# Two-pass 128-row stationary operand for the split down blocks of a mixture-of-experts layer, with VectorE adding the low rows of the result

**Profiler page.** How to read it: one execution, slowest core, us unless ns; L and a number is a source line. 1 busy time by engine, 2 the same in 40 slices (tenths; PEclk the granted TensorE clock), 3 DMA queues, 4 the chain that set the end, 5 groups by cost and what they waited for, 6 DMA issues and landing times.

```text
span 1643.5 us, 23306 instructions
## 1 busy us (share of the span) xinstructions
PE 1529.0 (93%) x7054; PEld 1044.7 (64%) x7054; DVE 1150.8 (70%) x1401; ACT 1017.7 (62%) x1336; POOL 116.1 (7%) x122
## 2 busy tenths in 40 slices
PE   6999999999799579999999999999999999999982
PEld 4999999976588456555555555555555555555550
DVE  4544574442453768878878878888887887888863
ACT  4433553333343368778877877877887787787761
POOL 3000000000200000001000101100010010000010
PEclk9999999985699689999999999999999999999996
DMA  9866655520164249999999999999999999999964
GB/s 215 212 179 177 163 148 153 154 103 0 52 230 154 77 184 371 405 400 396 409 406 392 407 407 393 409 404 400 397 412 404 394 411 406 400 405 406 396 286 155
DMA packets 172793, 487.80 MB, mean 297 GB/s; under 512 B 14081, under 2 KB 112433, under 8 KB 122305
## 3 DMA queue, kind: packets, MB, share of 16 engines
q1 hardware_dynamic: 169120, 478.52, 77.3%
q0 software_dynamic: 3632, 8.76, 1.9%
HBM read 480.94 MB, written 18.87 MB: 304 GB/s over the span
## 4 chain that ended last, share of the span: by engine, by line
PE 81%; DVE 8%; ACT 6%; issue 3%; DMA 1%; SPq 0%; DVEq 0%; ACTq 0%; POOLq 0%
PE bank L1757 14%; PE bank L1735 13%; PE bank L1736 10%; PE bank L1472 6%; PE bank L1474 6%; PE bank L1473 6%; DVE lo L408 5%; PE bank L1747 4%; PE bank L1748 4%; PE bank L1749 4%; ACT yrow L880 3%; PE bank L1775 2%; ACT hi L402 2%; PE bank L1665 2%; PE bank L1667 2%
## 5 line engine op out<-in xcount | busy, mean ns | idle before, releaser
L408 DVE TENSOR_TENSOR lo<-raw,hi 128x1024 fp32r<-128x1024 f32 x636 | 734.7, 1212 | 54.4 <-ACT hi L402 54.3
L402 ACT CAST hi<-raw 128x1024 fp32r<-128x1024 f32 x636 | 625.7, 1049 | 31.6 <-PE bank L1736 27.6
L1735 PE MATMUL bank<-hi,xs 128*128 128x512 f32 x1024 | 437.4, 427 | 29.7 <-DVE lo L408 26.3
L1736 PE MATMUL bank<-lo,xs 128*128 128x512 f32 x1024 | 406.9, 397 | 0.0
L1735 PEld LDWEIGHTS bank<-hi,xs 128*128 128x128 f32 x1024 | 193.6, 189 | 169.2 <-DVE lo L408 129.3
L367 DVE TENSOR_TENSOR lo<-raw,hi 128x1024 fp32r<-128x1024 f32 x134 | 164.0, 1231 | 177.2 <-ACT hi L359 177.1
L359 ACT CAST hi<-raw 128x1024 fp32r<-128x1024 f32 x134 | 139.1, 1047 | 209.3 <-PE bank L1474 173.3
L1472 PE MATMUL bank<-uh,hi 128*128 128x272 f32 (+1 forms) x784 | 227.9, 291 | 5.7 <-DVE lo L367 2.9
L1757 PE MATMUL bank<-raw,hf 128*64 128x512 f32 x512 | 226.6, 595 | 0.0
L1474 PE MATMUL bank<-uh,lo 128*128 128x272 f32 (+1 forms) x784 | 226.4, 289 | 0.0
L1473 PE MATMUL bank<-ul,hi 128*128 128x272 f32 (+1 forms) x784 | 226.2, 289 | 0.0
(11 more groups left out here) (299 smaller groups left out, 1256.0 us busy)
## 6 DMA issues: line engine op xcount, KB each, us to landing
raw<-in_w_exp_gate_dram SPq DMA_DIRECT2D x128, 1024.0 KB, 8.3
raw<-in_w_exp_up_dram SPq DMA_DIRECT2D x128, 1024.0 KB, 6.9
raw<-in_w_exp_down_dram SPq DMA_DIRECT2D x128, 1024.0 KB, 8.3
raw<-in_w_in_dram SPq DMA_DIRECT2D x48, 1024.0 KB, 6.1
raw<-in_w_out_dram SPq DMA_DIRECT2D x16, 1024.0 KB, 5.2
yk<-expert_rows SPq DMA_DIRECT2D x8, 512.0 KB, 7.9
resid<-in_x_dram SPq DMA_DIRECT2D x1, 2048.0 KB, 9.0
resid<-in_x_dram POOLq DMA_DIRECT2D x1, 2048.0 KB, 7.8
```

What stands on the lines that cost most here:

```text
L402: act.copy(hi[(u.h0 + s) % SPLIT][:, :], raw[u.slot][:, s * HALF:(s + 1) * HALF]).then_inc(hi_ready, 1)
L408: dve.tensor_tensor(lo[(u.h0 + s) % SPLIT][:, :], raw[u.slot][:, s * HALF:(s + 1) * HALF], hi[(u.h0 + s) % SPLIT][:, :].bitcast(F32), ALU. ...
L1735: pe.matmul(bank[b][:, :], x, part(hi[g], i % 2, 512), start=(q == 0 and i == 0), stop=False)
L1736: ins = pe.matmul(bank[b][:, :], x, part(lo[g], i % 2, 512), start=False, stop=(q == 3 and i == 3))
```

**Old kernel.**

- median of 3 runs: 1644.13 us (1643.48 to 1644.43)
- profiled execution, its own time: 1645.18 us
- its span: 1643.5 us
- busy share of the span: TensorE / VectorE / ScalarE: 93% / 70% / 62%
- the same from 1000 to 1100 us: 98% / 85% / 78%
- DMA from 1000 to 1100 us: busy share 0.99, 403 GB/s
- granted TensorE clock from 1000 to 1100 us: 1.00

**Computes.**

```python
for g in range(N_GROUPS):
    hg = jax.nn.silu(jnp.einsum('nd,edf->nef', xt, w_g[g])) * jnp.einsum('nd,edf->nef', xt, w_u[g])
    y = y + jnp.einsum('nef,efd->nd', hg * combine[:, g, :, None].astype(hg.dtype), w_d[g])
```

**Patch.** The two split down blocks use all 128 columns of `hs` (64 of high part, 64 of low part) as the stationary operand, in two passes, `hi` and `lo`, in place of three passes with 64 columns each. Their result has low rows 64 to 127 in the same four banks; the native blocks still add to rows 0 to 63. ScalarE now copies the low rows out to `ylo`, once the first native block is done, and VectorE adds the high rows to them into `yrow`, at the place in its program that follows the first two units of a step. VectorE's loop over the experts has its first step taken out of it. As the program now has it:

```diff
@@ ScalarE: in place of result(n), called at the same three places
-            def result(n):
-                act.wait_ge(native_used, 2 * n + 2)
+            def result_lo(n):
+                act.wait_ge(native_used, 2 * n + 1)
                 act.wait_ge(idx_ready, n + 1)
                 for q in range(4):
-                    ins = act.copy(yrow[:, 512 * q:512 * (q + 1)], bank[2 + q][0:SLOTS, :]).then_inc(y_ready, 1)
+                    act.copy(ylo[:, 512 * q:512 * (q + 1)], bank[2 + q][SLOTS:P, :]).then_inc(y_lo_out, 1)
...
@@ VectorE
+            def result(n):
+                dve.wait_ge(native_used, 2 * n + 2)
+                for q in range(4):
+                    dve.wait_ge(y_lo_out, 4 * n + q + 1)
+                    dve.tensor_tensor(yrow[:, 512 * q:512 * (q + 1)], bank[2 + q][0:SLOTS, :],
+                                      ylo[:, 512 * q:512 * (q + 1)], ALU.add).then_inc(y_ready, 1)
...
-                with dve.Fori(1, E) as e:
+                def step(e, later):
...
                     for j in range(8 + SPLIT_DOWN):
                         lo_of(dve, step_unit(j, n))
+                        if j == 1 and later:
+                            result(n - 2)
                         if j == 4:
                             hidden_lo(n - 1)
...
+                step(1, False)
+                with dve.Fori(2, E) as e:
+                    step(e, True)
                 n = E * r + E
                 hidden(n - 1)
+                result(n - 2)
                 hidden_lo(n - 1)
                 for q in range(SPLIT_DOWN):
                     lo_of(dve, last_unit(q, r))
+                result(n - 1)
...
@@ TensorE
-                    o = bank[2 + i][0:SLOTS, :]
-                    pe.matmul(o, hs[:, q, 0:SLOTS], part(hi[g], i % 2, 512), start=(q == 0), stop=False)
-                    pe.matmul(o, hs[:, q, SLOTS:2 * SLOTS], part(hi[g], i % 2, 512), start=False, stop=False)
-                    ins = pe.matmul(o, hs[:, q, 0:SLOTS], part(lo[g], i % 2, 512), start=False, stop=False)
+                    pe.matmul(bank[2 + i][:, :], hs[:, q, :], part(hi[g], i % 2, 512), start=(q == 0), stop=False)
+                    ins = pe.matmul(bank[2 + i][:, :], hs[:, q, :], part(lo[g], i % 2, 512), start=False,
+                                    stop=(q == SPLIT_DOWN - 1))
...
                     ins = pe.matmul(bank[2 + i][0:SLOTS, :], hf[:, q - SPLIT_DOWN, :], part(raw[u.slot], i, 512),
-                                    start=False, stop=(q == 3))
+                                    start=False, stop=(q == 3), skip_group_check=True)
```

More of the change, by code:

```diff
@@ L211, in hybrid_layer @@
         yrow = ex2("yrow", [SLOTS, D])
+        ylo = ex2("ylo", [SLOTS, D])
         xs = ex2("xs", [P, KD, 2 * SLOTS], F32R)
@@ L325, in hybrid_layer @@
         idx_ready = sem("idx_ready")
+        y_lo_out = sem("y_lo_out")
         y_ready = sem("y_ready")
@@ L912, in step @@
                         if j == 1 and later:
-                            result(n - 2)
+                            result_lo(n - 2)
                         if j == 4:
@@ L932, in _ @@
                     hi_of(act, last_unit(q, r))
-                result(n - 1)
+                result_lo(n - 1)
                 act.wait_ge(y_ready, 4 * n)
```

**Forecast.** VectorE was taken to pace the expert loop; per step +1.0 us from additions less 0.8 us from TensorE's tail gave +0.2 us, some 5 us over 31 steps: 1649 us, 1639 to 1661 us 8 times in 10.

**After the run.** The edit saved 0.57% of the run time.

The kernel after takes 1634.45 us (median of 4 runs, 1634.17 to 1635.37) against 1644.17 us before (1643.48 to 1644.43): the ratio is 0.9943, with a 95% interval from 0.9925 to 0.9960. The forecast was 1649 us.

The account below looks back on a forecast made before the run.

Parts of the forecast that it names:

- VectorE sets the pace, though TensorE shows 98% busy: Expert loop: VectorE paces a step of about 31 us, standing still only twice, for 3.4 us and 1.6 us.
- Only 0.8 of TensorE's 1.9 us counts: Split down blocks: 8 fewer matmuls save 1.9 us, but TensorE's lag behind VectorE only falls from 2.0 to about 1.2 us.
- The additions put the fifth half 1.0 us later: VectorE, between fourth and fifth half: four additions of 0.676 us, 2.7 us, against 1.65 us formerly idle, delay about 1.0 us.
- The sum: Each expert step: +1.0 - 0.8 = +0.2 us, over 31 steps some 5 us slower: 1649 us.
- The old copy's idle time goes away: Before the fifth half: ScalarE's earlier copy removes VectorE's 1.65 us idle; native blocks end before the additions begin.
- The last expert: End of the last expert: the change adds a few tenths of a us.
- DMA at 99% busy leaves little to gain: Whole kernel: with DMA already 99% busy, little more than the forecast's change can be gained in any case.
- The strongest way to the other side: Expert step: additions overlap to 2.4 us, TensorE's tail shrinks 1.2 us, step falls 0.4 us: 1632 us; no separate chance given.

**Why the prediction was wrong.**

The main cause of the measured outcome: a step of the expert loop, which VectorE paces, fell from 31.60 to 31.45 us. The two passes took 0.8 us from it and the additions gave back only 0.65 us, where 1.0 us was expected. The forecast was 0.2 us slower per step; it came out 0.15 us faster. Over 31 steps that is 11 of the 14.6 us between the forecast (1649 us) and the time (1634.45 us).

In each step VectorE subtracts twenty halves of a weight unit, 1024 columns each (`lo<-raw,hi`). The additions stand between its fourth and its fifth half.

- **VectorE sets the pace, though TensorE shows 98% busy: right.** With the two passes alone in the kernel before the step was 30.81 us and the kernel 1621.0 us; with a third pass put back beside the additions the step was 32.32 us and the kernel 1664.3 us. Each change to VectorE's path or to the tail behind it came through in the step, with TensorE's busy share at 95 to 98% in all of them.
- **Only 0.8 of TensorE's 1.9 us counts: right.** TensorE ended its last split matmul 2.0 us behind VectorE's last half before, and 1.25 us after. VectorE's wait that follows fell from 3.36 to 2.56 us. With TensorE's part of the change alone the step fell by 0.79 us. The rest of the 1.9 us turned into TensorE's own waiting for `lo`: 101 waits in the split down blocks from 800 to 1600 us, where there were 32.
- **The additions put the fifth half 1.0 us later: this is the step that failed.** It took four times the mean duration of a like operation, 4 x 0.676 = 2.7 us, less the 1.65 us in which VectorE had been idle. The additions last 0.672 us each, but they start every 0.60 us, since one begins before the one ahead has ended. Four of them hold VectorE for 2.40 us. The first also begins 0.08 us before the fourth half's end, so the gap is 2.32 us. The delay is 2.32 - 1.65 = 0.67 us. The step shows the same: 0.64 us between the kernel after and the two passes alone, and 0.65 us between the kernel with a third pass put back and the kernel before, once the difference of their waits is taken off. The size could have been read in the trace of before, where the gate sum lasts 0.68 us and the next operation of VectorE starts 0.60 us behind its start (the two lines below). The Trainium skill (Perfetto Trace Analysis, Optimizing Scalar/DVE Operations) says that the write-acknowledgement part of an instruction's profiled latency overlaps with the next instruction; the traces agree that the next one starts before this one's end, by 0.07 us here.

```profile
1004.02 0.68 DVE L1333 TENSOR_TENSOR gate_sb<-bank,gate_sb 64x512 f32<-64x512 f32 x1
1004.62 6.88 DVE L408 TENSOR_TENSOR lo<-raw,hi 128x1024 fp32r<-128x1024 f32 x6
```

- **The sum.** Over 31 steps, 0.2 us each is 6.2 us and not 5, so the terms as they stood gave 1650 us. With 0.67 us in place of 1.0 us they give -0.13 us a step and 1640 us. Nearly all of the other 5.6 us down to the measured time lie, in the first pair of profiles, ahead of the loop (3.3 us), in its first step (0.85 us) and at the last expert (1.2 us); the forecast had none of these as a gain.
- **The old copy's idle time goes away: right.** The 1.65 us ahead of the fifth half were ScalarE's copying of results after the second native block (one of the two down blocks that are multiplied straight from `raw`). Now it copies from 1015.55 us on, while the native blocks still run, and VectorE no longer waits for `hi` there. The native blocks end at 1017.21 us and the additions start at 1018.58 us, as forecast. The copy's earlier place alone does not remove all of the 1.65 us: with the additions left out, VectorE still waited 0.81 us there.
- **The first step: missed.** It has no results to add, so it only gained: VectorE's wait at its end fell from 3.36 to 2.57 us, and the step from 31.53 to 30.68 us (30.70 to 29.36 us in the second profile of each kernel).
- **The last expert: a few tenths of loss forecast, a gain measured.** From the last hidden product to the copying or adding of its results the time fell by 1.3 us. The first split matmul came 0.8 us sooner, as ScalarE no longer copied results (2.03 us) just ahead of the halves that it needs. The split matmuls took 6.43 us for 16 where 24 had taken 7.04 us. Both kernels ran part of them at the lower level of TensorE's clock (granted 0.57 and 0.79 as means), behind 3.0 and 3.8 us in which TensorE had been idle. How many fell to it differs by the run: the second profiles had 5.47 and 8.15 us. The additions last 2.47 us where the copies lasted 2.03 us, and all that follows took 0.1 us more with them.
- **The rest, 3.3 us, lies ahead of the experts,** where nothing was changed. A second run of each kernel moved the loop's start by as much (606.8 and 610.1 us before, 603.4 and 607.2 us after). From the loop's start to the end, the kernel is 6.6 us faster in the first pair of profiles and 8.8 us in the second. So about two thirds to three quarters of the difference lie in what the change touches (6.6 of 9.9 us and 8.8 of 11.7 us of span); the rest isn't shown to belong to it.
- **DMA at 99% busy leaves little to gain: too strict.** The share was 0.99 at 404 GB/s before. The two passes alone ran at 413 GB/s and 24 us faster than before. Only without the additions, at 418 GB/s, did ScalarE wait for weights for more than 2 us in all (50 us from 800 to 1560 us), and the step went from 29.95 us, before these waits came, to some 30.5 us. The Trainium skill (SBUF — State Buffer, "SBUF: two separate sides") puts the DMA side's limit at about 436 GB/s. The runs here stay somewhat below it, at 418 GB/s as a mean.
- **The strongest way to the other side** had additions every 0.6 us and a tail of TensorE that shrinks by 1.2 us, for 1632 us. The first part came true. The second did not: the tail behind VectorE's last half shrank from 2.0 to 1.25 us, by 0.8 us, as the forecast itself had it. That the time came out near 1632 us is owed to the stretches ahead of the loop and at its two ends, and is luck.

**What to carry to other kernels.**

Work that is moved onto the engine that sets the pace is priced by the distance from one start to the next in the timeline, not by the mean duration of a row; here that was 0.60 against 0.676 us, which moved the forecast of a step from 0.2 us slower to 0.13 us faster. A saving on another engine counts only as far as it shortens that engine's lag behind the pacing one where a wait hangs on it (0.8 of 1.9 us). Before a small difference is put down to a change, compare the starts of the same operation ahead of the changed part: here a third of the difference was there already, and a repeated run of either kernel moved it by as much.

**What the runs showed of the hardware.**

**The scatter's issue on GpSimd waits for VectorE.** The indirect DMA that scatters the results took 0.90 us of GpSimd before and 6.71 us after. GpSimd's timeline of the kernel before, then of the kernel after:

```profile
1026.23 0.90 POOL L640 DMA_INDIRECT expert_rows<-yrow,idx  x1 [22.09 <-ACT yrow L880]
```

```profile
1021.93 6.71 POOL L642 DMA_INDIRECT expert_rows<-yrow,idx  x1 [15.60 <-DVE yrow L1357]
```

Before, it started 0.09 us ahead of a row of six subtractions on VectorE (1026.32). After, it started 0.95 us into such a row, which ran from 1020.98 to 1027.86, and it ended 0.78 us behind the row. At the last expert of the kernel after it started at 1586.83, within a row of four subtractions that ended at 1590.68, took 4.63 us, and ended again 0.78 us behind. No other engine waits for it in the lists of waits, and the next scatter is a step away. The Trainium skill (SBUF — State Buffer, "Who interferes with whom") says that GpSimd and VectorE share a pair of ports, that the one that issues first holds it, and that an operation of VectorE with two inputs in SBUF contends with a GpSimd instruction that reads SBUF. The subtractions have both inputs in SBUF, and the issue of the scatter, which takes its row numbers from `idx`, agrees with this where it comes second. Where it came first, by 0.09 us, VectorE's row was not held: its six subtractions took 6.90 us, against 6.88 us in the kernel after.

How long the issue is held is not settled. In the kernel after it lasted to the end of the whole row in every step of the loop from the second on. But in the kernel with a third pass put back three of 32 scatters ended within such a row:

```profile
1032.07 3.30 POOL L642 DMA_INDIRECT expert_rows<-yrow,idx  x1 [16.46 <-DVE yrow L1357]
```

That row of six ran without a gap from 1031.11 to 1037.99 us, and the issue ended 2.6 us before its end, 0.8 us behind the end of its third subtraction. No run here took the subtractions away from under the issue, so the cause is read from the timing alone.

**The stages ahead of the experts have no fixed length.** The kernel before took between 1640.3 and 1648.8 us over all its runs. For the first and the second profile of the kernel before, and then of the kernel after, TensorE's granted clock was 0.89, 0.94, 1.00 and 0.94 from 200 to 230 us, where TensorE was idle for 2.3 to 2.9 us from 210 to 215 us, and 0.59, 0.58, 0.62 and 0.57 from 340 to 440 us; the loop started at 606.8, 610.1, 603.4 and 607.2 us. Over all eight profiles, the three with 1.00 from 200 to 230 us reached the loop first (602.3 to 603.4 us), the two with 0.89 at 606.7 and 606.8 us, and the three with 0.94 at 607.2 to 610.6 us. So the full clock in this stretch goes with the earliest start, but a higher one does not always go with an earlier one. What tips the clock in one run and not in another stays open, and so does whether the change has a part in it. From 1000 to 1300 us it was 1.00 in all kernels whose profile is shown here.
